# Two channel groups of the pooling branch moved between the attention heads, the last attention items closer together, five record buffers loaded by SyncE

**Profiler page.** One profiled execution on the slowest core, in us unless ns is written; L12 is line 12 of the kernel. 1 busy time (PEld: TensorE's weight loads), 2 busy tenths in 40 slices (PEclk: granted clock), 3 DMA queues, 4 the chain that ended last, 5 costly groups with the idle time before them and its releaser, 6 DMA issues.

```text
span 3078.7 us, 43401 instructions; the slowest of 8 cores (3063.2 to 3078.7 us)
## 1 busy us (share of the span) xinstructions
PE 2961.7 (96%) x17984; PEld 1694.0 (55%) x17984; DVE 1609.4 (52%) x2755; ACT 962.2 (31%) x1908; POOL 199.3 (6%) x378
## 2 busy tenths in 40 slices
PE   4999999999879999999999999979999999999998
PEld 3777755555434448548458444434466475485443
DVE  2454312213552657667567553715576676575545
ACT  3555313313532321221221242504212212212334
POOL 1000000000000000000101010000000000001000
PEclk9999999999999999999999999989999999999999
DMA  9323432222262444544544645682445445546442
GB/s 214 115 102 117 74 64 47 36 50 47 50 188 51 76 83 84 95 83 76 101 85 83 112 93 111 197 187 48 83 79 100 83 83 96 83 88 111 89 96 110
DMA packets 102805, 290.20 MB, mean 94 GB/s; under 512 B 35536, under 2 KB 39248, under 8 KB 95568
## 3 DMA queue, kind: packets, MB, share of 16 engines
q0 software_dynamic: 54368, 196.27, 36.6%
q1 hardware_dynamic: 41712, 83.61, 8.3%
q10 hardware_dynamic: 6528, 7.54, 0.8%
HBM read 459.31 MB, written 24.31 MB: 157 GB/s over the span
## 4 chain that ended last, share of the span: by engine, by line
PE 67%; DMA 3%; DVE 2%; ACT 1%; issue 1%; POOL 0%; ACTq 0%; DVEq 0%
PE bank L964 32%; PE bank L761 16%; PE bank L1002 14%; PE bank L742 3%; DMA ring<-wo 2%; PE bank L899 1%; DMA recf<-rec_d 1%; PE bank L1025 1%; DMA ring<-wd 0%; DVE Tp L1649 0%; DVE ff L1439 0%; ACT xnb L1224 0%; PE bank L891 0%; ACT hn L1158 0%; DVE xnb L1731 0%
## 5 line engine op out<-in xcount | busy, mean ns | idle before, releaser
L761 PE MATMUL bank<-ring,hn 128*128 128x512 bf16 x2048 | 469.5, 386 | 27.2 <-DMA ring<-wo 23.9
L742 PE MATMUL bank<-xa,ring 128*128 128x512 bf16 (+1 forms) x2304 | 407.4, 334 | 5.5 <-ACT uT L1132 3.8
L761 PEld LDWEIGHTS bank<-ring,hn 128*128 128x128 bf16 x2048 | 201.5, 99 | 274.9 <-DMA ring<-wo 29.4
L964 PE MATMUL bank<-A,ring 128*128 128x512 bf16 x1344 | 317.5, 379 | 0.0
L742 PEld LDWEIGHTS bank<-xa,ring 128*128 128x128 bf16 x2304 | 222.7, 98 | 156.6 <-issue 4.7
L964 PE MATMUL bank<-hn,ring 128*128 128x512 bf16 x1344 | 303.8, 379 | 0.0
L964 PEld LDWEIGHTS bank<-A,ring 128*128 128x128 bf16 x1344 | 131.5, 98 | 158.5
L964 PEld LDWEIGHTS bank<-hn,ring 128*128 128x128 bf16 x1344 | 131.5, 98 | 158.6
L761 PE MATMUL bank<-ring,xa 128*128 128x512 bf16 x768 | 172.4, 379 | 0.9 <-DVE xa L1059 0.9
L1224 ACT ACTIVATE xnb<-h 128x2048 bf16<-128x2048 f32 x48 | 91.8, 1913 | 259.7 <-DVE h L1741 160.5
L964 PE MATMUL bank<-hn,w4q 128*128 128x512 bf16 x672 | 158.7, 379 | 0.0
(11 more groups left out here) (154 smaller groups left out, 4144.7 us busy)
## 6 DMA issues: line engine op xcount, KB each, us to landing
ring<-wg POOLq DMA_DIRECT2D x88, 512.0 KB, 6.7
ring<-wu POOLq DMA_DIRECT2D x88, 512.0 KB, 6.7
ring<-wd POOLq DMA_DIRECT2D x88, 512.0 KB, 7.0
xb<-xs SPq DMA_DIRECT2D x32, 1024.0 KB, 4.9
ring<-wi POOLq DMA_DIRECT2D x40, 512.0 KB, 14.9
ring<-wo POOLq DMA_DIRECT2D x32, 512.0 KB, 9.1
ring<-wl POOLq DMA_DIRECT2D x32, 512.0 KB, 10.9
out<-yb SPq DMA_DIRECT2D x16, 1024.0 KB, 4.5
```

The source lines that it names most:

```text
L742: inst = nc.tensor.matmul(dst, lhs(k), rhs(k), start=(k == 0), stop=(k == KC - 1))
L761: inst = nc.tensor.matmul(dst, lhs(k), slots_n[SLOT[c]][:, kk, :], start=(n == 0 and kk == 0 and not begun), stop=(n == len(cs) - 1 and kk ...
L964: inst = nc.tensor.matmul(psum(s), w_[:, kk, :], a_[:, kk, :], start=(m in (4, 3) and kk == 0), stop=(m not in (4, 3) and kk == 7), skip_g ...
```

**Timings so far.**

- time, median of 3 runs: 3084.04 us (3077.34 to 3630.24)
- profiled execution, its own time: 3080.48 us
- its span on the slowest core (5): 3078.7 us; the 8 cores 3063.2 to 3078.7 us
- PE busy: 2961.7 us, 96% of the span
- DVE busy, ACT busy: 1609.4 us (52%), 962.2 us (31%)
- mean granted TensorE clock, core 5: 0.988

**Computes.**

```python
def pool_mixer(u, pool_w, pool_scale):        # u: (B,S,512), four groups of 128 channels
    cs = pad(cumsum(u, axis=1))
    for gi, w in enumerate((2, 4, 8, 16)):    # trailing mean of w tokens minus the token
        outs.append((c[:, 1:] - prev) / cnt - uf[..., sl])
    mixed = einsum('bsgc,gcd->bsgd', stack(outs), pool_w)
    return mixed.reshape(B, S, 512) * pool_scale

def dilated_mixture_attention(q, k, v, rel_bias):   # 3 groups of 4 heads, dilation 1, 4, 16
    for gi, (window, dil) in enumerate(((128, 1), (512, 4), (2048, 16))):
        o, l = dilated_window_attention(q[..., hs, :], k[..., hs, :], v[..., hs, :], rel_bias[:, hs], window, dil)
    alpha = softmax(lses, axis=group)        # shares of the groups, per token and head slot
    return outs * alpha[..., None]

def reference(x, p, ...):
    xn = rms_norm(x, norm_mix_g);  u | q | k | v = xn @ w_in
    h = x + concat([pool_mixer(u), dilated_mixture_attention(q, k, v)]) @ w_out
    hn = rms_norm(h, norm_ffn_g)
    h = h + (silu(hn @ w_gate) * (hn @ w_up)) @ w_down
    h = h + sigmoid(rms_norm(h, norm_ple_g) @ w_ple_gate) * (p @ w_ple_proj)
    return rms_norm(h, final_norm_g)
```

**Modification.** In group 0 of the heads, ahead of head 1 and head 2, the plan now sets pooling groups 3 and 2; groups 1 and 0 stay behind the heads. The items of the last head are spread over 5 fills in place of 9. The record blocks start at a planned 28 us after the last head, 3.5 us apart, and the output projection is planned from 44 us on. Since `hn` lies over the heads' K and Q, groups 3 and 2 are mixed into a buffer of their own (`mos`), the own half goes to device memory (`pmix0_d`) and comes back into `hn` by a new step PI. Record loads of the first half of the tokens are issued by SP in place of ACT, into five buffers in place of three. The arithmetic is the same. Hunks that only rename buffers and signals are left out.

```diff
@@ -148,12 +148,14 @@
         seg.append(((g, -1), start, t))
         for j in range(4):
             start = t
+            if g == 0 and j in (1, 2):
+                t = pooling(4 - j, t)
             for c in range(5):
                 t = fill(t, FILL if c or g == 1 else 1.6, "K", g, j, c)
             for c in range(1, 5):
                 t = fill(t, FILL, "Q", g, j, c)
             seg.append(((g, j), start, t))
-    seg.append(("U", t, t + 9 * FILL))
+    seg.append(("U", t, t + 5 * FILL))
     for n in range(len(seg) - 1):
         key, a, b = seg[n]
         if key[1] < 0:
...
@@ -164,22 +166,29 @@
         at(a2 - 2.0, "NBS", key[0], key[1])
         for i in range(0, 16, 2):
             items(a2 + 1.0 + (b2 - a2) * i / 16, [(key[0], key[1], i), (key[0], key[1], i + 1)])
-    last_items = seg[-1][2]
     start = t
-    for c in (3, 2, 1, 0):
-        t = fill(t, 1.6, "UH", c)
-        for r in range(4):
-            t = fill(t, FILL, "U", c, r)
-        for n in range(4):
-            tp = t + 1.3 + n * (0.75 * (c + 2))
-            at(tp, "PY", c, n)
-            tm = tp + 0.75 * (c + 2) + 0.6
-            at(tm, "M", c, n)
-            at(tm + 0.4, "E", ("M", c, n))
-            if n == 3:
-                at(tm + 1.5, "MO", c)
+    for c in (1, 0):
+        t = pooling(c, t)
+        if c == 1:
+            at(start + 9.5, "PI")
     for b in range(8):
-        mix_block(0, b, t - 20 + 4.2 * b)
+        mix_block(0, b, start + 28 + 3.5 * b, turn=5.6)
+    return max(t, start + 44)
+
+
+def pooling(c, t):
+
+    t = fill(t, 1.6, "UH", c)
+    for r in range(4):
+        t = fill(t, FILL, "U", c, r)
+    for n in range(4):
+        tp = t + 1.3 + n * (0.75 * (c + 2))
+        at(tp, "PY", c, n)
+        tm = tp + 0.75 * (c + 2) + 0.6
+        at(tm, "M", c, n)
+        at(tm + 0.4, "E", ("M", c, n))
+        if n == 3:
+            at(tm + 1.5, "MO", c)
     return t
 
 
...
@@ -580,7 +590,8 @@
         uT = [sb(f"uT{i}", [128, 2064], F32, R + 8256 * i) for i in range(2)]
         TT_ = [sb(f"Tp{i}", [128, 528], F32, R + 16512 + 2112 * i) for i in range(2)]
         pooled = [sb(f"pooled{i}", [128, 512], BF16, R + 20736 + 1024 * i) for i in range(4)]
-        mo = [sb(f"mo{i}", [128, 8, 128], BF16, R + 24832 + 2048 * i) for i in range(2)]
+        mos = sb("mos", [128, 16, 128], BF16, R + 24832)
+        mo = [mos[:, 8 * i:8 * i + 8, :] for i in range(2)]
 
         hn = sb("hn", [128, KC, 8, 128], BF16, KQ0)
         h = sb("h", [128, 8, D], F32, XA)
...
@@ -590,8 +601,12 @@
         yb = [sb(f"yb{i}", [128, D], F32, R + 8192 * i) for i in range(2)]
         ppb = sb("ppb", [128, 2, D], BF16, R + 16 * K1)
         pTb = sb("pTb", [128, 2, 1024], BF16, R + 24 * K1)
-        recf = [sb(f"recf{i}", [128, 12, 66], F32, SCR + 3200 * i) for i in range(3)]
+        recf = [sb(f"recf{i}", [128, 12, 66], F32, o) for i, o in enumerate(
+            (SCR, SCR + 3200, SCR + 6400, TAIL + 8192, TAIL + 11392))]
         recb = [r[:].bitcast(BF16) for r in recf]
+
+        def rec_no(t, b):
+            return b % 3 if t else b % 5
         sg = [sb("sg0", [128, 512], F32, KQ0 + 32 * K1), sb("sg1", [128, 512], F32, KQ0 + 34 * K1),
               sb("sg2", [128, 512], F32, KQ0 + 36 * K1)]
         A1 = sb("A1", [128, 8, 512], BF16, TAIL)
...
@@ -910,6 +926,8 @@
                         elif t == 0:
                             for n in range(4):
                                 pe.wait_ge(copied_act, ("M", kk, n))
+                            if kk > 1:
+                                pe.wait_ge(pmix0_in, 0)
                         else:
                             pe.wait_ge(pmix_in[b], 1)
 
...
@@ -1135,12 +1153,15 @@
                 _, c, n = s
                 eng.wait_ge(filled, s)
                 eng.wait_ge(consts_in, "all")
-                eng.wait_ge(filled, ("PV", even(LAST_ITEM[(0, 2)])))
-                if n == 0 and c < 2:
-                    eng.wait_ge(pmix_out[c % 2], c + 2)
+                if c < 2:
+                    eng.wait_ge(filled, ("PV", even(LAST_ITEM[(0, 2)])))
+                if n == 0 and c < 3:
+                    eng.wait_ge(pmix_out[1 if c == 2 else 0], 3 if c == 2 else 2)
                 for m in range(4):
                     sv = src[:, m * 128:(m + 1) * 128].rearrange("p (l b r) -> p r b l", l=8, b=4)
-                    if m < 2:
+                    if c > 1:
+                        dst = mos[:, 4 * m + n, :]
+                    elif m < 2:
                         dst = hn[:, c, 4 * m + n, :]
                     else:
                         dst = mo[c % 2][:, 4 * (m - 2) + n, :]
...
@@ -1248,23 +1269,14 @@
                     if 8 * t + b >= 2:
                         act.wait_ge(fac_small, (*divmod(8 * t + b - 2, 8), "fac"))
                     nc.scalar.activation(fexp[b % 2][:], fdif[b % 2][:], AF.Exp, scale=-1.0).then_inc(fac_exp.sem, fac_exp.tick((t, b)))
-                elif k == "RL":
+                elif k == "RL" and s[1] == 1:
                     _, t, b = s
-                    B = 8 * t + b
-                    if t == 0:
-                        if b == 0:
-                            for i in range(len(ITEMS) - 8, len(ITEMS)):
-                                act.wait_ge(rec_out[i % 8], i)
-                            for i in range(len(ITEMS) - 4, len(ITEMS)):
-                                act.wait_ge(weighed, i)
-                                act.wait_ge(copied(("PV", even(i))), ("PV", even(i)))
-                    if B >= 3:
-                        act.wait_ge(filled, ("MT", *divmod(B - 3, 8), 1))
-                    if t == 1:
-                        act.wait_ge(filled, ("P", 0, "UP", 42, 5))
-                        act.wait_ge(ff_made, (0, 42, 0))
-                    nc.scalar.dma_start(out=recf[(8 * t + b) % 3][:].rearrange("p h c -> p (h c)"), in_=rec_d[B * 128:(B + 1) * 128, :]
-                                      ).then_inc(rec_in[(8 * t + b) % 3].sem, rec_in[(8 * t + b) % 3].tick((t, b), 16))
+                    B = 8 + b
+                    act.wait_ge(filled, ("MT", 1, b - 3, 1) if b > 2 else ("MT", 0, 5 + b, 1))
+                    act.wait_ge(filled, ("P", 0, "UP", 42, 5))
+                    act.wait_ge(ff_made, (0, 42, 0))
+                    nc.scalar.dma_start(out=recf[rec_no(t, b)][:].rearrange("p h c -> p (h c)"), in_=rec_d[B * 128:(B + 1) * 128, :]
+                                      ).then_inc(rec_in[t][rec_no(t, b)].sem, rec_in[t][rec_no(t, b)].tick((t, b), 16))
                 elif k == "MP":
                     _, t, b = s
                     if b == 0:
...
@@ -1919,8 +1931,32 @@
                     c = s[1]
                     for n in range(4):
                         sp.wait_ge(copied_act, ("M", c, n))
-                    nc.sync.dma_start(out=pmix_d.rearrange("b p c n -> c p b n")[c], in_=mo[c % 2][:]
+                    half = mo[1] if c > 1 else mo[c]
+                    if c > 1:
+                        nc.sync.dma_start(out=pmix0_d[c - 2], in_=mo[0]
+                                          ).then_inc(pmix_out[c % 2].sem, pmix_out[c % 2].tick((c, "own"), 16))
+                    nc.sync.dma_start(out=pmix_d.rearrange("b p c n -> c p b n")[c], in_=half
                                       ).then_inc(pmix_out[c % 2].sem, pmix_out[c % 2].tick(c, 16))
+                elif k == "PI":
+                    for i in range(2):
+                        sp.wait_ge(pmix_out[i], 2 + i)
+                    sp.wait_ge(filled, ("PV", even(LAST_ITEM[(0, 2)])))
+                    for i in range(2):
+                        nc.sync.dma_start(out=hn[:, 2 + i, :, :], in_=pmix0_d[i]).then_inc(pmix0_in.sem, pmix0_in.tick(i - 1, 16))
+                elif k == "RL" and s[1] == 0:
+                    _, t, b = s
+                    if b == 0:
+                        for i in range(len(ITEMS) - 8, len(ITEMS)):
+                            sp.wait_ge(rec_out[i % 8], i)
+                        for i in range(len(ITEMS) - 4, len(ITEMS)):
+                            sp.wait_ge(weighed, i)
+                            sp.wait_ge(copied(("PV", even(i))), ("PV", even(i)))
+                    elif b in (3, 4):
+                        sp.wait_ge(filled, ("UH", 0))
+                    elif b > 4:
+                        sp.wait_ge(filled, ("MT", 0, b - 5, 1))
+                    nc.sync.dma_start(out=recf[rec_no(t, b)][:].rearrange("p h c -> p (h c)"), in_=rec_d[b * 128:(b + 1) * 128, :]
+                                      ).then_inc(rec_in[t][rec_no(t, b)].sem, rec_in[t][rec_no(t, b)].tick((t, b), 16))
                 elif k == "XL":
                     _, t, b, e = s
                     if t == 0:
```

More of the change, by code:

```diff
@@ L513, in build @@
     pmix_d = nc.dram_tensor("pmix_d", [8, 128, 4, 128], BF16, kind="Internal").ap()
+    pmix0_d = nc.dram_tensor("pmix0_d", [2, 128, 8, 128], BF16, kind="Internal").ap()
     with ExitStack() as st:
@@ L641, in build @@
```

(15 more changed lines are left out.)

**Estimate beforehand.** The prediction took TensorE, busy 96% of the span, to bound the kernel. 15 us less idle time, perhaps 3 from the clock, 2 off for new waits: 3080 minus 16 gives 3064 us, range 3050 to 3078.

**After the run.** The kernel needs nearly the same time, 0.16% more.

The changed kernel takes 3088.42 us (median of 20 runs, 3083.93 to 3531.52) against 3084.76 us for the kernel before (20 runs): ratio 1.0016, interval 1.0009 to 1.0024, so about 5 us slower. The prediction said 16 us faster.

What follows compares the result with a forecast made beforehand.

Steps and rivals of the forecast that it cites:

- The change removes no TensorE work, and TensorE bounds the kernel: Whole kernel: TensorE is busy 96% of the span and its work stays the same.
- Of 25.3 us idle behind the heads 10 are left, 15 us are saved: Two 66 us windows behind the heads, idle 8.7 and 16.6 us: 10 us idle left, 15 us saved.
- About 22 us from last value product to first transposed record: Behind the last item, before the change: chain of record out and in, factor, scaling, transpose and eviction, about 22 us.
- The waits of the two moved groups vanish in the heads, where VectorE has room: Heads, with VectorE busy 41 of 144 us: waits of two groups, about 15 us of projection each, vanish.
- 2 us off for new waits: Term taken off the saving: 2 us for new waits; the wo wait stays about as it is.
- The clock gives back 3 us: Slow stretches follow idle ones, so less idle time gives back perhaps 3 us more through the clock.
- The `wo` wait stays as it is: Wait for wo, 5.8 us: stays about the same, since weight and residual loads only move earlier together.
- ScalarE no longer holds the record loads: Record merging behind the heads: ScalarE is freed of the record loads; no size of its own.
- The closer items: Last eight pairs of items: packed into five fills instead of nine; no size of its own.
- The way to a slower kernel that the prediction named: Denser items crowd ScalarE; TensorE waits at each item and for the record chain, some 35 us idle, 3090 us.

**Why the prediction was wrong.**

The forecast was 3064 us; it measured 3088.4 us, ratio 1.0016 to the kernel before. **The main cause is the move itself.** With groups 3 and 2 placed between the heads and nothing changed but what that needs, the kernel was 0.44% slower than before (1.0029 to 1.0059), 13.5 us; with the items closer as well, it was still 0.39% slower; only the record loads on SyncE with five buffers brought it down to 0.16%. Below, "the stage" runs from head 1 of group 0 to the first transpose of the norm behind the output projection, 295.3 us before and 298.0 us after, mean of eight cores.

1. *The change removes no TensorE work, and TensorE bounds the kernel: right.* What differs in the stage is idle time and clock alone.

2. *Of 25.3 us idle behind the heads 10 are left, 15 us are saved: the step that failed.* Up to the first norm transpose the idle time of TensorE behind the heads was 32.1 us before and 29.4 us after, mean of eight cores: 2.6 us saved and not 15. The prediction named the right chain, from the last item through its record out and in, its share, its scaling and its transpose, and took it for mostly covered by about two projections, the mixes and the first output products. TensorE work behind the last items is what hides that chain. The move put 30 us of it where TensorE was full already (1.6 us idle in 105.6 us of heads). From the last value product to the first output product TensorE had 38.4 us before, 27.8 us after. With the move alone it had 18.6 us; TensorE then sat 9.5 us at one place before the first transposed record (core 5), and VectorE 6.1 us for the record itself (core 2). Up to the first output product the idle time behind the heads rose from 14.9 to 22.3 us in the changed kernel, to 26.2 us with the move alone. When 40 matmuls of no use, 8.6 us at full clock, were put into that hole, the stage grew by 1.4 us only, and the first output product came 0.4 us later; the time of the whole kernel grew by 3 us or more, which stays open. The uncovered chain is not all of it. The closer items brought waits of their own for ScalarE's copies of the outputs, 3.9 us on core 5, which the kernel with the move alone did not have. And with none, one and both groups moved, all else alike, the spans, averaged over the cores, were 3.2, 7.1 and 12.8 us above those of before, though with one group moved the first transpose waited for no record on any core, and the heads idled 6.5 us against 1.7 us before. So the dose shows what the move costs, and waits in the heads are a part of it (step 4).

3. *About 22 us from last value product to first transposed record: read rightly, but not a latency.* It is 22.1 us before and 22.6 us after on core 5, but 13.1 to 14.6 us on the eight cores with the move alone. The rest is order. In the changed kernel the record was in at 872.7 us (its load issued at 869.09 us, 3.6 us to landing), and VectorE took it up at 878.84 us, behind pooling sums that had waited for the last projection:

```profile
875.64 0.69 DVE L1661 TENSOR_TENSOR Tp<-uT 128x512 f32<-128x512 f32 x1 [9.47 <-ACT uT L1150]
...
878.84 0.16 DVE L1689 TENSOR_TENSOR fmin<-recf 128x4 f32<-128x4 f32 x1
```

   VectorE idled 9.5 us and then worked in its written order. The Trainium skill, page "PSUM — Partial Sum Buffer", section "Engine vs sequencer instructions", calls the queues of ScalarE and VectorE strict FIFO; the trace agrees, 878.84 us against a record that was in at 872.7 us. With the merging planned 3 us earlier the chain was 19.7 us, and the ratio 1.001 in place of 1.0016, which these intervals don't separate.

4. *The waits of the two moved groups vanish in the heads, where VectorE has room: wrong, 3.6 us.* The heads had 1.6 us of idle TensorE before and 5.1 us after on core 5 (1.7 and 5.3 us over the eight), on a VectorE that is busy 43% of the time. The two longest waits are for one item's copy behind a pooling sum of several additions, 1.60 us, and for an exponential, 1.13 us. A mean busy share says nothing about one queue's order. The prediction took 2 us off for new waits, but named none in the heads.

5. *The clock gives back 3 us: wrong in sign.* TensorE does the same work in the stage, yet its busy time rose from 261.5 to 263.2 us (mean of eight cores), and the granted clock between the heads and the first output product fell from 0.93 to 0.83. In the changed kernel TensorE is busy 4.8 of the 12 us before the first output product, and its granted clock is 0.56 there; the first twelve transposes run at 0.50, 1.2 of 2.4 GHz, and take 1.46 us and not 0.83 us. The Trainium skill, page "TensorE: Matmul & The Clock Gate", section "What's actually happening", gives 1.2 GHz as the clock after idling; the trace agrees, 0.50 granted right behind the hole of 9.5 us in the run with the move alone. With the 40 matmuls in that hole the same transposes ran at full clock, in 0.83 us.

6. *The `wo` wait stays as it is: right*, 5.80 us before and 5.71 us after.

7. *ScalarE no longer holds the record loads: right, and the largest help in the change, though the sum gave it no term of its own.* With the loads back on ScalarE in three buffers the kernel was at 1.0039 (1.0022 to 1.0055) and not 1.0016, some 7 us, and the stage 307.8 us and not 298.0 us. In the changed kernel the first four loads are issued within 1.8 us of each other; on ScalarE those from the fourth on each wait for a transpose, and the stretch of output products on core 5 took 98.5 us, not 88.9 us. How much of it is the engine and how much the two more buffers was not separated.

8. *The closer items were counted as a gain.* Alone, with the early merging, they gave a ratio of 1.001 (0.9999 to 1.0022) and spans 3.8 us longer on average; on top of the move they gave nothing that the intervals separate (1.0044 and 1.0039).

The way to a slower kernel that the prediction named, TensorE waiting for output copies at the items and for the record chain, was in part the true one. That its 3090 us lie 2 us from the measured time is luck: it wanted 10 us more idle time than before, and the stage has 1 us more.

**What to carry to other kernels.**

Work of the bottleneck engine that can run while a latency chain runs is cover; before moving it to a stretch that is already full, find the last chain that it hides and ask what the engine will do meanwhile. A wait in the profile that looks like waste of the moved work may be the place where two delays already overlap, so removing it uncovers the other. Useless work put into the hole is a cheap test: if it costs less than its duration, the hole is latency, and other work belongs there. Read it over all cores and over the whole time; here the stage took 1.4 us for 8.6 us of work, and the kernel 3 us or more.

**What was not expected.**

Adding 8.6 us of matmuls behind the last mix of the kernel with the move alone raised the clock of the stretch up to the first output product from 0.81 to 0.88, and left the stretch as long as it was, 72.1 against 71.9 us, mean of eight cores. Packing the last items from nine fills into five, with record stores of 33 KB each, met a new wait: VectorE stood 3.95 us for a free output buffer whose store was under way, in the changed kernel on core 5.

```profile
848.96 0.42 DVE L1643 CUSTOM_DVE_ANT_0 tneg<-bank,nb 128x256 f32<-128x256 f32 x1 [3.95 <-DMA rec_d<-ostf]
```
